# Expert weights as whole 32 KB rows in five slots, with the rows of a pass selected in the pass: a hybrid decoder layer on one core

**Profiler page.** One profiled execution on the slowest core, in us unless ns is written; L12 is line 12 of the kernel. 1 busy time (PEld: TensorE's weight loads), 2 busy tenths in 40 slices (PEclk: granted clock), 3 DMA queues, 4 the chain that ended last, 5 costly groups with the idle time before them and its releaser, 6 DMA issues.

```text
span 1839.2 us, 20667 instructions
## 1 busy us (share of the span) xinstructions
PE 1664.6 (91%) x8216; PEld 989.7 (54%) x8216; DVE 738.4 (40%) x945; ACT 522.1 (28%) x725; POOL 58.6 (3%) x75
## 2 busy tenths in 40 slices
PE   6999999999999999898888888888888888888797
PEld 5888888888888888553222223232222223232485
DVE  4456676555555665532222312122222312122464
ACT  5453434445544444431110111110110110110454
POOL 0000000000010000100000000000000000000000
PEclk8999999999999999999999999899999999999999
DMA  7443344444455564659999999999999999999941
GB/s 294 182 175 147 143 178 172 149 183 183 173 209 204 188 236 158 263 244 429 424 428 425 427 426 425 427 425 428 425 427 426 426 427 425 427 425 428 397 171 58
DMA packets 50493, 561.31 MB, mean 305 GB/s; under 512 B 4752, under 2 KB 4880, under 8 KB 8080
## 3 DMA queue, kind: packets, MB, share of 16 engines
q1 hardware_dynamic: 50448, 560.66, 74.7%
HBM read 556.45 MB, written 4.19 MB: 305 GB/s over the span
## 4 chain that ended last, share of the span: by engine, by line
PE 49%; DMA 46%; DVE 2%; ACT 2%; issue 1%; SPq 0%; DVEq 0%; ACTq 0%
DMA ring<-in_w_gate 44%; PE acc L1304 12%; PE acc L1306 12%; PE acc L1305 12%; PE acc L1513 4%; PE big L1306 2%; PE big L1304 2%; PE big L1352 2%; PE big L1305 2%; DMA ring<-in_halves 1%; PE big L1502 1%; PE mid L1297 0%; PE mid L1256 0%; DVE hT_lo L811 0%; DVE bite_lo L823 0%
## 5 line engine op out<-in xcount | busy, mean ns | idle before, releaser
L823 DVE TENSOR_TENSOR bite_lo<-ring,bite_hi 128x1024 fp32r<-128x1024 f32 x272 | 333.1, 1242 | 241.7 <-ACT bite_hi L484 241.0
L484 ACT ACTIVATE bite_hi<-ring 128x1024 fp32r<-128x1024 f32 x272 | 287.0, 1060 | 337.7 <-PE acc L1306 308.0
L1304 PE MATMUL acc<-bite_hi,hT_hi 128*128 128x512 f32 x832 | 330.3, 397 | 11.3 <-DVE bite_lo L823 8.7
L1306 PE MATMUL acc<-bite_lo,hT_hi 128*128 128x512 f32 x832 | 326.1, 392 | 0.0
L1305 PE MATMUL acc<-bite_hi,hT_lo 128*128 128x512 f32 x832 | 325.8, 392 | 0.0
L1530 PE MATMUL big<-xslot,arena 128*32 128x512 f32 x1024 | 251.1, 665 | 56.8 <-DMA xslot<-in_w_down 55.6
L1170 DVE TENSOR_TENSOR xtok<-xtok,big 128x512 f32<-128x512 f32 x256 | 175.7, 688 | 189.0 <-PE big L1551 189.0
L1551 PE MATMUL big<-work,hT_all 128*128 128x512 f32 x512 | 236.9, 605 | 1.2 <-ACT work L707 1.2
L1513 PE MATMUL acc<-ring,arena 128*32 128x512 f32 x1536 | 185.9, 598 | 38.1 <-DMA ring<-in_w_gate 36.6
L1304 PEld LDWEIGHTS acc<-bite_hi,hT_hi 128*128 128x128 f32 x832 | 157.5, 189 | 46.5 <-DVE bite_lo L823 14.3
L1530 PEld LDWEIGHTS big<-xslot,arena 128*32 128x32 f32 x1024 | 60.3, 120 | 222.0 <-issue 190.2
(11 more groups left out here) (249 smaller groups left out, 1170.4 us busy)
## 6 DMA issues: line engine op xcount, KB each, us to landing
ring<-in_halves SPq DMA_DIRECT2D x67, 2048.0 KB, 7.8
ring<-in_w_gate SPq DMA_DIRECT2D x64, 2048.0 KB, 26.8
xslot<-in_w_down SPq DMA_DIRECT2D x64, 2048.0 KB, 25.6
ring<-in_w_up SPq DMA_DIRECT2D x32, 2048.0 KB, 26.3
xslot<-in_w_up SPq DMA_DIRECT2D x32, 2048.0 KB, 27.5
xtok<-in_x SPq DMA_DIRECT2D x4, 512.0 KB, 5.8
ring<-in_halves SPq DMA_DIRECT2D x4, 512.0 KB, 8.7
xtok<-in_x SPq DMA_DIRECT2D x2, 1024.0 KB, 11.3
```

Of the source, the lines that this page charges most:

```text
L484: nc.scalar.activation(bite_hi[:, BITE * buf:BITE * (buf + 1)], ring[slot][:, BITE * quarter:BITE * (quarter + 1)], ACT.Copy)\
L823: tt(bite_lo[:, at], ring[slot][:, BITE * quarter:BITE * (quarter + 1)], bite_hi[:, at].bitcast(F32), ALU.subtract).then_inc(lo_ready, 1)
L1304: mm(dst, x_hi, y_hi, start=start, stop=False)
L1306: return mm(dst, x_hi, y_lo, start=False, stop=stop)
```

**Starting point.**

| | us |
|---|---|
| median of three runs | 1841.51 |
| the profiled execution, device time | 1840.98 |
| its span, first to last instruction | 1839.2 |
| TensorE matmuls busy | 1664.6 (91% of the span) |
| VectorE busy | 738.4 (40%) |
| ScalarE busy | 522.1 (28%) |
| GpSimd busy | 58.6 (3%) |
| read from memory | 556.45 MB, 305 GB/s over the span |

**Reference program.**

```python
h = rmsnorm(x, norm_mix_g); proj = h @ w_in                # 2048 x 11264
o_hgrn, o_moba = hgrn2_mixer(...), moba_mixer(...)         # 8 heads of 128 each
merged = sigmoid(gate_a) * (o_hgrn @ w_up_hgrn) + sigmoid(gate_b) * (o_moba @ w_up_moba)
x = x + merged @ w_out
# hier_moe on hf = rmsnorm(x, norm_ffn_g): one of 4 groups, then 2 of its 8 experts per token
for each expert e (32):  y += weight * ((silu(xr @ w_gate[e]) * (xr @ w_up[e])) @ w_down[e])
x = x + y
hp = rmsnorm(x, norm_ple_g)
x = x + sigmoid(hp @ w_ple_gate) * (p @ w_ple_proj)        # the PLE head
return rmsnorm(x, norm_final_g)
```

**Modification.**

- **Weights.** The host lays the expert matrices out so that each of the 128 partitions has one row of 32 KB for each matrix. A load is a whole matrix of 4 MB. There are five slots (a and b over the dense ring and bite_hi, c over hT, d and e the halves of the arena). Pass 0 uses d, e, a; pass 1 uses b, c, d; from pass 2 on e, b, a. Expert 0's up and gate are loaded in the w_out stage, its down at its end, then expert 1's gate and up.
- **Pass order.** Passes 0 to 31 are experts 0 to 31, known without a table; passes beyond them are for experts with more than 32 slots. The table is made during pass 0 (`pass_table`), and the register loop starts at pass 2 (on SyncE at load 3).
- **No gather ahead.** In pass m, VectorE makes the selection columns of pass m + 1 (`columns_of_next`, five small steps), TensorE selects the rows from xtok with eight matmuls (`dispatch`), ScalarE copies them (`window_rows`), TensorE turns them with four transposes (`turn_window`), VectorE scales them into `win` (`window`). GpSimd has no work in the passes. The sums go to a new y_all, since xtok must stay.
- **Down** cycles over four groups of rows instead of two.
- **PLE projection** is computed between pass 1 and pass 2, and stays on the chip. Its 2.25 MB are loaded behind up(1)'s use.
- **Opening.** x and the first weight half come in alternate quarters; ScalarE's table is loaded at the start; each pair of turned chunks is followed by its bite; the squares of x and the root move to bites 8 to 10 of the dense loop.
- **PLE head.** Its halves go to slots that the loop doesn't use; at the start of the head, VectorE makes the adds of the last pass ahead of the bites' rests, two of four turns come behind bites 0 and 1, and the squares are spread over bites 4 to 7.

```diff
 # SyncE, around the passes
+            load_down(0, slot_a, a_in)
             sp.wait_ge(bite_used, DENSE)
-            for i in range(RING, XRING):
-                load_expert(0, i)
+            load_gate(1, slot_b, b_in)
+            load_up(1, slot_c, c_in)
+            sp.wait_ge(gate_done, 1)
+            load_down(1, slot_d, d_in)
+            sp.wait_ge(up_done, 1)
+            load_gate(2, slot_e, e_in)
+            sp.wait_ge(up_done, 2)
+            sp.dma_start(proj_sb, ple_proj).then_inc(s["proj_in"], 16)
+            sp.dma_start(p_T, pt).then_inc(s["proj_in"], 16)
+            load_up(2, slot_b, b_in)
+            load_down(2, slot_a, a_in)
...
-            with sp.Fori(1, passes) as n:
-                e = sp.value_load(tab[0:1, bass.ds(n + EXPERT_OF, 1)], min_val=0, max_val=EXPERTS - 1)
-                for i in range(XRING):
-                    sp.wait_ge(slot_used[i], n)
-                    load_expert(e, i)
+            with sp.Fori(3, passes) as n:
+                e = sp.value_load(tab[0:1, bass.ds(n, 1)], min_val=0, max_val=EXPERTS - 1)
+                sp.wait_ge(gate_done, n)
+                load_gate(e, slot_e, e_in)
+                sp.wait_ge(up_done, n)
+                load_up(e, slot_b, b_in)
+                sp.wait_ge(down_done, n)
+                load_down(e, slot_a, a_in)
 # TensorE, one pass
+            def dispatch(n):
+                pe.wait_ge(s["cols_ready"], n + 1)
+                for t in range(TT):
+                    for q in range(TILES):
+                        ins = mm(mid[WIN * q:WIN * (q + 1), 512:1024], sel[:, t, :], x_t[t][:, 512 * q:512 * (q + 1)],
+                                 start=t == 0, stop=t == 1)
+                ins.then_inc(s["xw_ready"], 1)
+            def expert(m, slots, landed_at, begin=False):
+                (gate_in, w_g), (up_in, w_u), (down_in, w_d) = slots
+                pe.wait_ge(s["win_ready"], m + 1)
+                pe.wait_ge(gate_in, landed_at[0])
+                half_hidden(acc[0], w_g).then_inc(gate_done, 1)
+                if not begin:
+                    for v in range(8):
+                        combine(m + (-1), v)
+                pe.wait_ge(up_in, landed_at[1])
...
+                half_hidden(acc[1], w_u).then_inc(up_done, 1)
+                turn_weights(m)
+                dispatch(m + 1)
+                pe.wait_ge(s["selT_out"], m + 1)
+                pe.wait_ge(s["gu_out"], m * 2 + 1)
+                folded(0)
+                turn_window(m + 1)
+                pe.wait_ge(s["gu_out"], m * 2 + 2)
+                folded(1)
+                pe.wait_ge(down_in, landed_at[2])
+                pe.wait_ge(s["hid_ready"], m + 1)
...
+                for n in range(4):
+                    for c in range(FC):
+                        rows = slice(WIN * c, WIN * (c + 1))
+                        ins = mm(big[rows, 512 * n:512 * (n + 1)], hid[:, c, :],
+                                 w_d[:, D * c + 512 * n:D * c + 512 * (n + 1)], start=True, stop=True)
+                ins.then_inc(down_done, 1)
 # ScalarE, in the dense loop
+                if g in AT_SQUARES:
+                    squares(AT_SQUARES.index(g))
+                if g == AT_SQUARES[1] + 1:
+                    root(0)
+                    act.wait_ge(s["r0_ready"], 1)
```

More of the change, by code:

```diff
@@ L105, with build_layer @@
 LEARNED_AT, N_LEARNED = columns(LEARNED)
[L108 to L114, removed]
+def build_layer(nc, x, pt, halves, ple_proj, learned, router, consts, masks, w_gate, w_up, w_down, g_final, out):
     with ExitStack() as ctx:
@@ L159, in build_layer @@
         merged_hi, merged_lo = hT_hi, hT_lo
-        xT = chunks(arena[:, 0:DC * TOK], DC)
+        y_t = [y_all[:, t * D:(t + 1) * D] for t in range(TT)]
+        xT = chunks(work[:, 0:4 * TOK], 4)
         def slab(n, k=1):
@@ L195, in build_layer @@
[L195 to L204, removed]
@@ L387, in _ @@
-            sp.dma_start(proj_back, projected.rearrange("t p d -> p t d")).then_inc(s["proj_again"], 16)
-            sp.wait_ge(s["big_filled"], passes * 8 + DC)
+                sp.dma_start(ple_ring[i % RING], halves[DENSE_HALVES + i]).then_inc(ple_in[i % RING], 16)
+            for i in range(RING):
+                load_ple(i)
+            sp.wait_ge(up_done, passes)
             sp.dma_start(g_fin, g_final.partition_broadcast(P)).then_inc(s["g_fin_in"], 16)
@@ L602, in _ @@
                     root_table()
+                for c in range(3):
+                    if g == last_bite(U_OUT // 2 + c) + 6:
+                        router_rows(c)
+                if block == U_END // 2 - 1:
+                    router_rows(3)
                 if block is not None and block >= U_OUT // 2:
@@ new lines, in expert @@
+            def expert(m, first=False, begin=False):
+                columns_of_next(m)
+                if begin:
+                    pass_table()
+                else:
+                    for v in range(8):
+                        add(m + (-1), v, first)
+                dve.wait_ge(s["selT_ready"], m + 1)
+                pair()
+                window(m + 1)
+                hidden(m)
+                rows_out(m)
+            window(0)
+            expert(0, begin=True)
+            expert(1, first=True)
@@ L1185, in _ @@
             dve.wait_ge(s["tab_ready"], 1)
             passes = dve.value_load(tab[0:1, PASSES:PASSES + 1], min_val=EXPERTS, max_val=MAX_PASSES)
-            with dve.Fori(1, passes) as m:
-                for v in range(8):
-                    add(m + (-1), v)
-                hidden(m)
-                rows_out(m)
-            for b in range(BUFS):
-                lo_ple(b)
-            for v in range(8):
-                add(passes + (-1), v)
-                if v in (3, 5, 7):
-                    turned_lo(2, learnt("g_ple"), (2 * v - 6, 2 * v - 2))
@@ L1198, in _ @@
-            turned_lo(2, learnt("g_ple"), (DC - 4, DC))
-            mean_squares(2)
-            factors(2)
+            with dve.Fori(2, passes) as m:
+                expert(m)
+            g_ple = learnt("g_ple")
+            for v in range(6):
+                add(passes + (-1), v)
+            turned_lo(2, g_ple, (0, 2))
+            lo_ple(0)
+            for v in range(6, 8):
+                add(passes + (-1), v)
+            turned_lo(2, g_ple, (2, 4))
+            lo_ple(1)
+            turned_lo(2, g_ple, (4, 8))
@@ new lines, in expert, with project @@
+                ins.then_inc(down_done, 1)
+            def project(v):
+                if v >= 4:
+                    pe.wait_ge(s["proj_out"], v - 3)
+                for k in range(2):
+                    ins = mm(p_bank(v), p_T[:, k, P * (v % 2):P * (v % 2 + 1)],
+                             proj_sb[:, k, 512 * (v // 2):512 * (v // 2 + 1)], start=k == 0, stop=k == 1)
+                ins.then_inc(s["proj_done"], 1)
+            dispatch(0)
+            turn_window(0)
+            expert(0, ((d_in, slot_d), (e_in, slot_e), (a_in, slot_a)), (16, 16, 16), True)
```

858 lines of the change are left out of this document (381 added, 477 removed).

**Predicted.** Expert-matrix loads were taken to bound the passes. Savings of 8.8 (opening), 33.5 (to the last down) and 3.9 (head) made 46.2 off 1840.98: 1794.8, median 1795 us; forecast range 1786 to 1803, chance 0.58.

**After the run.** The kernel now needs 2.4% less time.

The kernel after takes 1796.18 us (median of 4 runs, 1795.77 to 1798.65), the kernel before 1841.05 beside it (1838.73 to 1842.46): ratio 0.9758, 95% interval 0.9745 to 0.9771. The profiled execution has a span of 1794.4 us against 1839.2, 44.8 less. The forecast was 1795.

What follows compares the result with a forecast made beforehand.

Steps and rivals of the forecast that it cites:

- The bound: Expert passes: each costs what loading its 12.58 MB costs; TensorE sets the time only outside the passes.
- The price of a load: Expert loads: one descriptor (row) costs 8.4 ns, so 32 KB rows make a pass 29.18 us instead of 29.52.
- the loop's term: Streamed expert passes: 29 of them, at 29.18 us instead of 29.52, save 9.9 us.
- The rival of a fixed cost per transfer: Expert loads: fixed cost falls with the transfer count; 29 TensorE-bound passes of 23.8 us, 1640 us in all; chance 0.01.
- TensorE in a pass: Expert pass: TensorE's work sums to 23.8 us and stays hidden under the 29.18 us of loads.
- The opening: Kernel start to dense block 1: block 1 starts at 39.6 instead of 48.4, saving 8.8 us (6 to 12).
- Between dense stage and first expert: Routing: without split, gather, selw or GpSimd work, the first gate starts at 771, 27 us earlier.
- The stream's start: First expert passes: the DMA starves after its first loads, and gate 3 is issued at 833.0.
- The two holes: DMA at the stream's start: some 8 us idle near pass 1 and 3 us before gate 3.
- the projections now lie on the path: Between passes 1 and 2: eight PLE projections, formerly hidden behind routing, add 32 matmuls of 0.45 us, 14.4 us.
- Last pass and head: Kernel end: low clock costs 1.2 us in the last pass; first PLE matmul 10.5 us after down; head saves 3.9.
- The middle term: Up to the last down's end: it comes at 1689.4 instead of 1722.9 in before's dense-stage clock, saving 33.5 us.

Runs made afterwards that it cites:

- the two kernels with 48 pieces: Kernel after with each expert matrix in 16 KB pieces as one transfer, or as two 2 MB transfers in 16 KB rows: 1803.64 us and 1802.74 us.
- the trace with two transfers: Kernel after with each expert matrix loaded as two 2 MB transfers in rows of 16 KB: 1802.74 us.
- the early squares: Kernel after with both opening squares ahead of bite 4's copy, and the root with block 0's table behind bite 8: 1792.08 us.

**Why the prediction was right, and where it was not.**

**The bound** (loads set the passes, TensorE is hidden): right. DMA share is 1.00, and more work in down left the period at 29.145.

**The price of a load**: right in kind, a little small. The prediction read 8.4 ns a row out of a difference of 0.07 us; it is 9.2. Period 29.15 instead of 29.18, the loop's term 10.9 instead of 9.9. That the price hangs on rows and not on transfers is shown by the two kernels with 48 pieces. The rival of a fixed cost per transfer is refuted.

**TensorE in a pass**: right. Gate's start to down's end is 23.0 at full clock (843.59 to 866.57), forecast 23.8. It also said that the clock would fall after the waits at the end of a pass and that the loop would cover it: the granted clock is 0.91 over the loop against 0.96 before, and the period doesn't show it.

**The opening: this step failed.** Its sum up to block 1 is near by luck, as two errors cancel. Bite 0 was forecast at the low clock to 15.8; it ran at 1.00 and ended at 13.9. Bite 4 was forecast without a wait; it waited 1.45, since ring 1's half landed at 23.1, not 22. Block 1 then starts at 39.48 (forecast 39.6), 8.9 earlier than before. But the prediction stopped its account there. Of the 8.9 only 6.85 arrive at the end of the dense stage. The wait of 2.77 for the moved squares put the clock down again: 0.67 in 39.40 to 44.00. In the trace with two transfers block 1 starts 0.2 earlier at full clock, and the stage behind it is 1.3 shorter (39.28 to 745.51, against 39.48 to 747.01). Another 0.5 is a wait at 64.30 that before does not have. The rest, 0.3, I can't place. With the early squares the dense stage ends 4.2 earlier again. What failed is thus the term of 8.8: it was taken as what the whole kernel gains, while the stage behind block 1 gave 2.1 of it back.

**Between dense stage and first expert**: 18.1 us instead of 17.1. The counts came as reckoned, but they and the dispatch ran at the low clock, 3.2 and 3.48 us where 1.6 and 1.9 stood in the sum; gate, for which the low clock had been set down, ran at full clock in the profiled run (7.07, forecast 8.4), and in others did not (9.59). So the low clock cost 3.2 us in one place, where 2.3 had been set down for another.

**The stream's start**: forecast 79.1 us from the end of the dense stage to the issue of gate 3; measured 77.6. The two holes are where they were put, the first somewhat smaller, the second larger (6 and 4 us by the windows of 788 to 796 and 820 to 828, forecast 8 and 3). But the prediction's words "the projections now lie on the path" hold for TensorE alone: taken out, their 14.0 us are worth 7.5 by the medians and 5.6 by the traces, since the DMA had work for the rest.

**Last pass and head**: forecast 10.5 us from down to the first PLE matmul, measured 10.3 (1682.4 to 1692.69). The last pass before that was mis-sized: the prediction allowed 1.2 us for the low clock, and it cost 4.3, as gate took 6.21 and down 5.34 instead of 3.64. From the last gate to the end of down that makes 27.3 us, forecast 25.0. Putting turns and adds first again costs 7.3 in this kernel, while the prediction gave the whole head 3.9 and the traces show 4.3 between the kernels: in before the same order cost less. There the first PLE matmul came 16.4 us after down, here 17.9; and from there to the end before needs 99.9 us, this kernel 101.8. What makes these differences was not tried.

**The sum**: 6.85 + 33.6 + 4.3 = 44.8 against 8.8 + 33.5 + 3.9 = 46.2. The 1.4 between them are the opening's 2.0 less the head's 0.4 and 0.1. The middle term fits to 0.1 us by luck. Within it the stream's start came 1.5 us better than forecast and the 29 passes 0.9, and the last pass 2.3 worse.

**What to carry to other kernels.**

When a stream of loads sets the time, count what it costs beyond its bytes in rows per DMA engine, and ask of every edit at its start whether it closes a hole in the DMA; an engine's work is worth only the hole behind it. When an operation is moved, its waits have to move with it, or the hole moves instead. And follow a gain from point to point through the trace, to the last one: a short wait may hand it back through the clock, and the clock of a stage that was not touched may add a gain that isn't there.

**What was not expected of the hardware.**

- Down in the order "two row groups, then the other two" takes 5.38 us in after's loop, at a clock of 1.00, where the same matmuls in two separate halves took 3.63 each, and over four groups take 3.64. As one pair alone needs 3.63, matmuls of the second pair must start while the first is still busy. In pass 0 of that kernel gate of pass 1 began at 780.77, while matmuls of down went on to 782.65. The Trainium skill (TensorEngine Tiling (Array Packing), Key Properties) says that different tiles of the array can load and multiply in parallel; the trace agrees, also for instructions that follow one another.
- The granted clock came out otherwise from trace to trace after nearly the same wait: block 1's first matmul took 0.77 us in some traces (39.48, after) and 0.47 in others (39.28, two transfers), behind waits of 2.77 and 2.81 us. Gate and up of pass 0 took 7.07, 8.62, 9.59 and 9.72 us behind the same routing. The last gate took 3.64 to 6.21 us behind waits of 1.75 to 6.00, and the stretch from it to the first PLE matmul took 33.4 to 37.6.
